# Hymba block on eight cores: output units cast behind the gated rows, their loads and c's spread reordered, pool products behind the first gated tile

### What is the reference?

```python
h = modulate(rms_norm(x, g_norm_mix), sh1, sc1)     # sh1 ... gt2: silu(c) @ w_ada + b_ada
u, p = split(h @ w_in)                              # 512 columns each
y = gelu(s5_mixer(u, ...))                          # diagonal complex SSM
val, gate = split(y @ w_glu + b_glu)
y_ssm = val * sigmoid(gate)                         # the gated rows, 4 tiles of 128 channels
y_pool = multiscale_pool(p, w_pool, b_pool, pool_scale)   # 4 windows, one 128x128 product each
x = x + gt1 * (concat(y_ssm, y_pool) @ w_out)       # 8 output units
h = modulate(rms_norm(x, g_norm_ffn), sh2, sc2)
v, g = split(h @ w_up);  g = causal_dwconv(g)
x = x + gt2 * ((silu(g) * v) @ w_down)
return rms_norm(x, g_norm_final)
```

### Which lines change?

SyncE's loads: output units 8 and 9 are issued ahead of the residual rows, units 10 and 11 behind them, modulation tile 16 goes from ahead of unit 8 to behind unit 11, and c's spread goes from ahead of unit 8 to behind unit 16. ScalarE and VectorE: the casts of units 8 and 9 stand behind the gated rows of tiles 1 and 2 instead of ahead of them; that of unit 10 stood ahead of the rows of tile 3 and now stands behind all of them, behind the columns of the third modulation part. TensorE: the four pool products stand behind the first gated tile instead of ahead of it, and the second gated tile waits for two pool rows to be taken out of its banks.

```diff
@@ -441,19 +441,19 @@
             load_unit(u)
         for n in range(8, 13):
             load_mac(n)
+        sp.wait_ge(y_mm, 8)
+        for n in range(13, 16):
+            load_mac(n)
+        load_unit(8)
+        load_unit(9)
         sp.dma_start(xo[:], I["xo"]).then_inc(ld_xo, 16)
-        sp.wait_ge(y_mm, 8)
-        for n in range(13, 17):
-            load_mac(n)
-        sp.wait_ge(mac_pe, 8)
-        sp.dma_start(csl2[:], I["c"].to_broadcast([P, D])).then_inc(ld_c, 16)
-        for macs, u in (((), 8), ((), 9), ((), 10), (range(17, 19), 11), (range(19, 21), 12), (range(21, 23), 13), (range(23, 24), 14),
-                        ((), 15), ((), 16)):
-            if u == 13:
-                sp.wait_ge(yt_mm, KS)
+        sp.wait_ge(yt_mm, KS)
+        for macs, u in (((), 10), ((), 11), (range(16, 19), 12), (range(19, 21), 13), (range(21, 24), 14), ((), 15), ((), 16)):
             for n in macs:
                 load_mac(n)
             load_unit(u)
+        sp.wait_ge(mac_pe, 8)
+        sp.dma_start(csl2[:], I["c"].to_broadcast([P, D])).then_inc(ld_c, 16)
         for u in range(17, NU):
             i, odd = divmod(u - U_FF - 12, 3)
             if odd == 0 and 0 <= i < KD:
@@ -698,8 +698,6 @@
             act.wait_ge(mix_f, w + 1)
             A.copy(mixh[:, 4 + w], mixf[w][:]).then_inc(mix_hi, 1)
         for t in range(KS):
-            if t:
-                unit_high(U_OUT + t - 1)
             if t == 3:
                 part_rows(2)
             act.wait_ge(g_mm, 2 * t + 2)
@@ -708,7 +706,10 @@
             A.activation(sig[t % 2][:], ps[GLU_BANK[t % 2] + 1][:, 0:MT], ACT.Sigmoid, bias=col("b_glu", KS + t)).then_inc(sig_r, 1)
             act.wait_ge(mix_f, 4 + t + 1)
             A.copy(mixh[:, t], mixf[t][:]).then_inc(mix_hi, 1)
+            if t in (1, 2):
+                unit_high(U_OUT + t - 1)
         part_columns(2)
+        unit_high(U_OUT + 2)
         unit_high(U_OUT + 3)
         for k in range(KD):
             unit_high(U_OUT + 4 + k)
@@ -1261,18 +1262,19 @@
         for w in range(4):
             mix_low(4 + w, w + 1)
         for t in range(KS):
-            if t:
-                unit_low(U_OUT + t - 1)
             dve.wait_ge(sig_r, t + 1)
             dve.wait_ge(mix_lo, t + 1)
             STT(mixf[t][:], ps[GLU_BANK[t % 2]][:, 0:MT], col("b_glu", t), sig[t % 2][:], ALU.add, ALU.mult).then_inc(mix_f, 1)
             mix_low(t, 5 + t)
+            if t in (1, 2):
+                unit_low(U_OUT + t - 1)
         dve.wait_ge(ld_xo, 32)
         mod_out(0)
         L(TT(conv_sum[:], col("conv", 0, NF), col("conv", NF, NF), ALU.add))
         L(TT(conv_sum[:], conv_sum[:], col("conv", 2 * NF, NF), ALU.add))
         L(TS(halo_off[:], col("tok_valid", PW - HALO, HALO), 1.0, 1.0, ALU.mult, ALU.subtract))
         mod_out(1)
+        unit_low(U_OUT + 2)
         unit_low(U_OUT + 3)
 
         def h_low(k):
@@ -1659,13 +1661,12 @@
                 last = T.transpose(ps[YT_BANK[b]][:, t * NC:(t + 1) * NC], yh[:, t, b * P:(b + 1) * P], ident[0:NC, 0:NC])
             last.then_inc(yt_mm, 1)
 
-        pe.wait_ge(pooled, 1)
-        pe.wait_ge(ld_wpw, 16)
-        for w in range(4):
-            if w == 3:
-                pe.wait_ge(yt_lo, 1)
-            T.matmul(ps[POOL_BANK[w]][:, 0:MT], wpw[:, w], pt[:, w, PW - HALO:], start=True, stop=True).then_inc(pool_mm, 1)
-
+        def pool_products():
+
+            pe.wait_ge(pooled, 1)
+            pe.wait_ge(ld_wpw, 16)
+            for w in range(4):
+                T.matmul(ps[POOL_BANK[w]][:, 0:MT], wpw[:, w], pt[:, w, PW - HALO:], start=True, stop=True).then_inc(pool_mm, 1)
 
         pe.wait_ge(yt_lo, KS)
         pe.wait_ge(part_out, 2)
@@ -1673,16 +1674,18 @@
             u = U_GLU + t
             pe.wait_ge(*lo_of(u))
             if t:
-                pe.wait_ge(mix_f, 3 + t)
+                pe.wait_ge(mix_f, 3 + t if t > 1 else 2)
             for part in range(2):
                 for k in range(KS):
                     c = slice(k * 2 * P + part * P, k * 2 * P + (part + 1) * P)
                     y = [a[:, k].rearrange("p c t -> p (c t)")[:, CH - HALO:] for a in (yth, ytl)]
                     last = three(ps[GLU_BANK[t % 2] + part][:, 0:MT], wh[u % NH][:, c], wl[u % NH][:, c], *y, k == 0, k == KS - 1)
                 last.then_inc(g_mm, 1)
-            if t == 3:
+            if t == 0:
+                pool_products()
+            elif t == 3:
                 part_cols(2)
-            elif t:
+            else:
                 mac_sums(range(4 * t + 4, 4 * t + 8))
 
         def out_half(m, ks):
```

### What did one profiled run look like?

The page is one execution under the profiler, slowest core; times in us unless marked ns, Lnnn a source line. Parts: engine busy times, 40 slices in busy tenths (PEclk is TensorE's granted clock), DMA queues, the critical chain, the costliest instruction groups (busy, mean ns, idle before and its releaser), DMA issues.

```text
span 511.3 us, 10582 instructions; the slowest of 8 cores (505.5 to 511.3 us)
## 1 busy us (share of the span) xinstructions
PE 459.8 (90%) x3510; PEld 394.3 (77%) x3510; DVE 370.2 (72%) x782; ACT 235.2 (46%) x453; POOL 42.2 (8%) x80
## 2 busy tenths in 40 slices
PE   4599987999697998789879999999999999999993
PEld 0166654778574887549758799999999999999993
DVE  4898236879899969475533558889898977787863
ACT  1362372852253533415433456555454555555443
POOL 2000000000000078407100000000000000000000
PEclk9989998999899998989897999999999999999996
DMA  7998513142211293659998441778687565555302
GB/s 223 306 328 258 184 52 114 42 125 47 78 42 42 46 199 96 219 97 305 332 331 311 149 141 46 248 246 264 229 265 245 157 222 165 192 163 203 125 1 84
DMA packets 28870, 88.52 MB, mean 173 GB/s; under 512 B 6864, under 2 KB 8016, under 8 KB 28304
## 3 DMA queue, kind: packets, MB, share of 16 engines
q1 hardware_dynamic: 26160, 86.72, 54.1%
q10 hardware_dynamic: 2656, 1.12, 0.9%
HBM read 83.50 MB, written 1.05 MB: 165 GB/s over the span
## 4 chain that ended last, share of the span: by engine, by line
PE 64%; DVE 18%; issue 7%; ACT 5%; DMA 4%; DVEq 1%; SPq 0%; ACTq 0%
PE bank L1758 12%; PE bank L1355 9%; PE bank L1357 9%; PE bank L1356 9%; PE bank L1461 4%; DMA w_raw<-units 3%; PE bank L1462 3%; PE bank L1468 3%; PE bank L1365 2%; PE bank L1557 2%; PE bank L1586 1%; PE bank L1590 1%; PE bank L1408 1%; PE bank L1520 1%; ACT w_h L529 1%
## 5 line engine op out<-in xcount | busy, mean ns | idle before, releaser
L1031 DVE TENSOR_TENSOR w_l<-w_raw,w_h 128x1024 fp32r<-128x1024 f32 x82 | 100.8, 1231 | 21.4 <-ACT w_h L529 21.1
L1355 PE MATMUL bank<-h_h,w_h 128*128 128x260 f32 (+1 forms) x352 | 99.7, 283 | 0.3 <-DVE h_l L1280 0.3
L1357 PE MATMUL bank<-h_h,w_l 128*128 128x260 f32 (+1 forms) x352 | 99.5, 283 | 0.0
L529 ACT CAST w_h<-w_raw 128x1024 fp32r<-128x1024 f32 x82 | 86.1, 1052 | 28.2 <-PE bank L1357 16.8
L1356 PE MATMUL bank<-h_l,w_h 128*128 128x260 f32 (+1 forms) x352 | 98.8, 281 | 0.0
L1355 PEld LDWEIGHTS bank<-h_h,w_h 128*128 128x128 f32 x352 | 66.3, 188 | 0.7 <-issue 0.6
L1356 PEld LDWEIGHTS bank<-h_l,w_h 128*128 128x128 f32 x352 | 66.3, 188 | 0.0
L1357 PEld LDWEIGHTS bank<-h_h,w_l 128*128 128x128 f32 x352 | 66.1, 188 | 0.0
L1461 PE MATMUL bank<-wu_h,x_h 128*128 128x512 f32 x120 | 52.2, 435 | 2.8 <-DVE u L966 2.8
L1758 PE MATMUL bank<-hid_h,w_h 128*128 128x256 f32 x176 | 49.9, 283 | 1.6 <-DVE hid_l L1330 1.6
L1758 PE MATMUL bank<-hid_h,w_l 128*128 128x256 f32 x176 | 49.8, 283 | 0.0
(11 more groups left out here) (324 smaller groups left out, 909.0 us busy)
## 6 DMA issues: line engine op xcount, KB each, us to landing
w_raw<-units SPq DMA_DIRECT2D x82, 512.0 KB, 4.7
mod_raw<-w_adr SPq DMA_DIRECT2D x24, 512.0 KB, 11.9
ada<-w_adr SPq DMA_DIRECT2D x16, 512.0 KB, 10.8
x_raw<-xu SPq DMA_DIRECT2D x16, 512.0 KB, 6.6
mod_raw<-w_ada SPq DMA_DIRECT2D x8, 512.0 KB, 5.4
x_own<-xo SPq DMA_DIRECT2D x2, 1120.0 KB, 12.8
wu_raw<-wu SPq DMA_DIRECT2D x4, 512.0 KB, 17.8
it_swapped<-it SPq DMA_DIRECT2D x4, 512.0 KB, 9.7
```

Of the source, the lines that this page charges most:

```text
L529: A.copy(wh[u % NH][:], raw[u % NR][:]).then_inc(ring_hi, 1)
L1031: TT(wl[u % NH][:], raw[u % NR][:], wh[u % NH][:].bitcast(F32), ALU.subtract).then_inc(ring_lo, 1)
L1355: T.matmul(out, sh, mh, start=first, stop=False)
L1357: return T.matmul(out, sl, mh, start=False, stop=last)
```

### How long did it take before?

| what | value |
|---|---|
| time, median of 3 (lowest to highest) | 513.81 us (513.58 to 514.30) |
| the profiled execution: its time, and the span of its slowest core | 512.81 us, 511.3 us |
| spans of the 8 cores | 505.5 to 511.3 us |
| busy share: TensorE, VectorE, ScalarE | 90%, 72%, 46% |
| chain that ended last: TensorE, VectorE, issue, ScalarE, DMA | 64%, 18%, 7%, 5%, 4% |
| of that chain, transfers of units (w_raw<-units) | 3% of the span |
| sizes of loads: a unit, a modulation tile, c's spread | 512 KB each |
| residual rows, one load | 1120 KB |

### What was expected?

The prediction took the landing of output unit 8, not TensorE, to bound the kernel from 244 to 271 us. Idle removed, 4.4 us, plus higher clock, 1.0, made 5.4 us: 508.4 us, range 505.5 to 511.3.

### What happened to the run time?

Run time went down by 1.3%.

With the change the kernel takes 506.63 us (505.89 to 508.05) against 513.69 us (512.95 to 514.30) of the kernel before on the same chip: the ratio is 0.9874, with a 95% interval of 0.9847 to 0.9900, so 5.1 to 7.9 us less. In the profiled executions the spans of the cores go from 505.5 to 511.3 us to 499.2 to 504.4 us.

What follows compares the result with a forecast made beforehand.

Steps and rivals of the forecast that it cites:

- Unit 8 lands about 6.5 us earlier: Output unit 8's load, issued ahead of residual rows, one modulation tile and c's spread (2.1 MB), lands near 255 us.
- Two idle times of TensorE go, 4.4 us: TensorE's waits ahead of gated tile 3 (2.23 us) and ahead of the modulation columns (2.19 us) both vanish.
- The higher clock: The output projection's first 20 or so matmuls may keep full clock: worth up to 1.9 us, counted as 1.0.
- slow case: Late modulation tiles, units 10 to 14 and later casts lose 6.5 us against 5.4 gained: 515.0 us; slower had chance 0.05.
- Its cast now stands behind tile 1's rows, so nothing waits for it: On ScalarE, unit 8's cast, placed after gated tile 1's rows, holds up nothing; part of the 4.4 us idle gain.
- The pool products' move brings little: On TensorE, the pool products take 3.39 us on either side of the first gated tile, so moving them gains little.
- The gain lasts to the end: TensorE is the bound from the output projection to the channel mixer, so the 5.4 us gain remains.
- The feared late modulation tiles and later units: Transfers at their limit until 281 us could bring modulation tiles and units 10 to 14 too late for the output projection.

### Why was the prediction right, and which of its terms were off?

**Main cause.** The kernel became 7.06 us faster (513.69 to 506.63 us; interval 5.1 to 7.9) because the first output unit lands earlier, ahead of the residual rows, one modulation tile and c's spread: 12.5 us behind the first transpose of y instead of 19.4, mean of the eight cores. Its cast stood ahead of gated tile 1's sigmoid in ScalarE's order and no longer holds it. With the new order of loads alone the kernel took 507.23 us (ratio 0.9893, interval 0.9861 to 0.9925), and the stretch from the first transpose to the first residual row took 31.17 us, against 37.27 before and 31.93 with the whole change. The next two units land earlier with it (13.8 instead of 20.8 us, and 19.2 instead of 22.3); no run moves one unit, or one of the three loads ahead of them, by itself.

The Trainium skill states the two rules behind this. Its page "PSUM — Partial Sum Buffer", section "Engine vs sequencer instructions", says that the queues of ScalarE and VectorE are strictly first in, first out; the trace agrees: before, the sigmoid began at 261.93 us, when the cast that had idled 5.86 us for its unit was nearly done. Its page "DMA: Bandwidth & Descriptors", section "Queues, rings and completion order", says that each DMA engine takes its descriptors in ring order, though a later one may finish its write before an earlier one; the trace agrees with the order: three units issued one behind the other landed in that order, 16.3, 16.9 and 17.5 us after their issue, and unit 8, issued ahead of the residual rows, 10.8 us after.

**Unit 8 lands about 6.5 us earlier, from 2.1 MB at 331 GB/s: right.** It was 6.9 us in the mean of the cores. The transfers ran at 311 to 332 GB/s before and at 334 to 340 GB/s after in the same slices; what changed is their order. Unit 8 was also issued 1.2 us earlier (1.7 instead of 2.9 us behind the first transpose, in the mean), and no run tells the two parts apart. On the slowest core it landed at 252.6 us and not near 255 (260.8 less 6.5 is rather 254.3), as that core's first transpose also began 1.5 us earlier.

**Two idle times of TensorE go, 4.4 us: right in kind, too large as a mean.** Both are gone on every core. But 2.23 and 2.19 us were those of the slowest core; over the eight cores the first was 0 to 3.52 us (mean 1.55) and the second 0.67 to 2.22 (mean 1.82), together 3.4. The stretch up to the modulation columns became 4.0 us shorter (27.77 to 23.75). No run settles the other 0.6 us; on two cores 3.4 us at half clock lay within this stretch before and are gone as well.

**The higher clock, counted as 1.0 us of at most 1.9: undersized.** Before, every core ran 3.4 to 6.8 us at half clock around the start of the output projection (0.50 from 272 to 276 us on the slowest core); after, none did (1.00 from 264 to 272). From the modulation columns to the first residual row the kernel before took 9.50 us (1.61 + 7.89) and the kernel with the new loads alone, with neither idle nor half clock there, 7.12 (1.03 + 6.09): the clock was worth 2.4 us. Of these the projection has 1.8, near the 1.9 that the prediction gave as the most for its first 20 or so matmuls; the rest is the modulation columns, which were also slow (1.61 against 1.03 us) and which the estimate left out.

**Not in the sum: the late cast of unit 10 costs 1.1 us.** The prediction had such a wait only in its slow case. With the change TensorE waits 0.83 us for that unit's low part, and the projection's first row takes 7.15 us from its first matmul, against 6.09 with the loads alone. So beside the new loads the new cast places cost about a microsecond of this stretch instead of giving any. In the whole time that can't be told: the ratios of the new loads alone and of the whole change, 0.9893 and 0.9874, lie within each other's intervals.

Together: 4.02 + 2.38 − 1.06 = 5.34 us, the measured shortening of the stretch (37.27 to 31.93). That the predicted 5.4 comes so near to it is luck: its term for the idle was 0.4 us too large, its term for the clock 1.4 too small, and a cost of 1.1 was left out. The time itself came out 1.8 us below the forecast (506.63 against 508.4).

**"Its cast now stands behind tile 1's rows, so nothing waits for it": true in the change, but not what was needed, and not true by itself.** With the casts moved alone the kernel took 510.90 us (ratio 0.9956, interval 0.9936 to 0.9976), some 40% of what the loads alone give. There the cast of unit 8 idled 4.64 us on the slowest core and held tile 2's sigmoid and the copy of the modulation part; TensorE idled 1.48 us and then ran at half clock. On the two cores where unit 8 landed later than 20.5 us behind the first transpose the stretch took 35.0 and 36.3 us, on the others 31.3 to 33.0, and those two cores had the longest spans.

**The pool products' move brings little: right.** Alone it gave 513.85 us (ratio 1.0016, interval 1.0001 to 1.0032) and a stretch of 37.26 us against 37.27. Undone within the change, the stretch was 32.28 instead of 31.93. But the products do not take 3.39 us on either side: behind the first gated tile they took 1.90 us on the slowest core, and the gated tile ran at half clock in their place (granted clock 0.57 from 244 to 248 us).

**The gain lasts to the end: right.** From the first to the eighth residual row every kernel took 25.31 us in the mean. The feared late modulation tiles and later units held TensorE nowhere in it, though not tile 16 alone but tiles 17 to 22 too are issued behind one more unit than before.

**What stays open.** The time fell by 7.06 us, the stretch by 5.34 in the mean. The difference lies within the interval. The time is that of the slowest core, and there the stretch fell by more in the profiled executions, from 37.96 to 31.43 us. The start of y's products, ahead of which all engines have the same instructions in all these kernels, lay at 222.1 to 223.7 us in the mean of the cores from one execution to another (222.1 with the change, 223.7 without the pool products' move, which has the same order of loads): such a difference between executions can cover part of the rest, and the stretch behind row 7 varies as well, but no run settled how the rest is made up.

### What carries over to other kernels?

Where a chain of waits runs through one long transfer, look at what was issued just ahead of it and when that is needed: bytes that are used later (here residual rows, a modulation tile and a broadcast row) went behind at no cost in this kernel, and a cast that waited for data needed no new place once the data was early. Moving the cast alone handed the wait to what then stood behind it, on the cores where the data came last. Price an idle time of TensorE together with the clock of the matmuls behind it, and take idle times from all cores, not from the slowest alone.

### What was new about the hardware?

A fall of TensorE's clock to half cost two thirds as much as the idle time around it: 2.4 us, from the modulation columns to the first residual row, against 3.4 us in the mean of the eight cores. Nor does every idle time bring the fall, and its length does not settle it: with the pool products' move alone, two cores idled 0.8 to 1.0 us and then 2.2 us in this stretch and kept the full clock, while the other six, with 1.3 to 2.8 us and then 2.2 us, ran 3.4 to 6.8 us at half. Yet in the kernel before three cores idled no more than 0.6 us and then 2.2 us, and fell all the same. With the casts moved alone, two cores fell after 1.5 and 1.6 us of idle ahead of the modulation columns, and a third with 1.6 us did not. The granted clock took two values only, 0.50 and 1.00 of full speed; the Trainium skill's page "TensorE: Matmul & The Clock Gate", section "What's actually happening", names the same two, 1.2 and 2.4 GHz.

The landing of one and the same load differs by 3 us from core to core (18.0 to 20.9 us behind the first transpose before the change) though all cores run one program. With the casts moved alone the two cores with the latest landing had the longest spans; in the kernel before it was not so, as the slowest core had unit 8 after 19.3 us.
